# Sigmoid and SiLU through tanh, a power for the root, and two streams for three, in layer 0 of a hybrid recurrent decoder

## The chip, the cores and the metric

The kernel runs on the 8 cores of one Trainium2 chip. Every core takes one prompt of 2048 tokens and a share of 16 of the 128 single-token samples, and does the same work as the others; no data goes between cores. The metric is the time of the slowest core for one execution, in microseconds (us). Engines are named as in the profile: PE (matrix products and transposes), DVE (VectorE), ACT (ScalarE), POOL (GpSimd) and SP (the queue that issues most DMAs).

## The reference, cut to what matters

Layer 0 is changed, layer 1 is not. `setup_inputs()` gives D_MODEL = 1024, SEQ = 2048, 8 prompts and 128 samples.

```python
def rg_lru(x, h0, w_r, b_r, w_i, b_i, lam):              # branch A
    r = sigmoid(x @ w_r + b_r)                           # block-diagonal, 8 blocks of 128
    gi = sigmoid(x @ w_i + b_i)
    log_a = -LRU_C * r * softplus(-lam)
    a = exp(log_a)
    u = sqrt(-expm1(2.0 * log_a)) * (gi * x)
    h = scan(h[t] = a[t] * h[t-1] + u[t])
...
def layer_ab(...):
    a_out = rg_lru(causal_conv(a_x)) * silu(a_gate)
    xbc = silu(causal_conv(b_xbc))                       # x, B, C of branch B
    y = ssd_scan(x, dt, a_neg, B, C) + b_d * x           # chunks of 128 tokens, 2 groups of 512 columns
    y = y * silu(b_z)
    y = y * rsqrt(mean(y * y over a group) + EPS) * b_norm_w
    h = h + concat(a_out, y) @ w_out
    h = h + sigmoid(h @ ple_gate) * (p @ ple_proj)
```

## The kernel before, in words

A core takes its prompt in two passes of 1024 tokens; pass 0 carries the 16 sample columns as well, so that its tiles are 1040 wide and those of pass 1 are 1024. Inside a pass the stages run one behind the other: `phase0` (load and transpose x), `rmsnorm`, `layer0_A` (branch A), `layer0_B` (branch B, group 0 and then group 1), in pass 0 `ssd_samples(0)` and `ssd_samples(1)` for the samples' states, `out_proj`, `ple`, `rmsnorm`, `layer1`, `ple`, `store_out`.

**Order.** Nothing schedules the program: each engine's instructions stand in the order in which the Python code issues them, and an instruction that waits holds up all behind it on its engine. The helpers `act` (L169), `acopy` (L172), `vcopy` (L175), `tt` (L178), `ts` (L182, L183), `stt` (L186), `mm` (L189) and `tp` (L192) record what each tile was last written and read by and put the waits in (`_wait`, L58), so most rows of the profile carry a helper's line and are told apart by their tiles. `run_streams(gens, skew, max_active)` steps up to `max_active` generators in turn, one `yield` each, and lets the next one in when one ends; the order of the work of chunks that run together follows from it.

**Branch A.** `chunk_gen(c)` does 128 of the 1024 channels over all tokens of the pass: projection, convolution (tile `xc`), the gates r and i (`rr`, `gi`), two exponentials (`aa`, `rr`), a square root and two products into `gi`, the scan into `hh`, and, in its last step, the gate projection whose evacuation `ev_g` makes the gate (`rr`) and the product into `mixT`. Eight chunks run through NS_A streams, each with a set of tiles of its own.

**Branch B.** For a group `g` the code issues three weight loads (`wx`, `wbcblk`, `zblk`), runs six `conv_gen` and then eight `ssd_gen(j)`, one for 128 tokens each, through NS_S streams. A chunk ends in `gate_norm_gen`: the z projection into a PSUM bank, the gate `sz`, the product `yy`, its squares, their sum `ssq`, the reciprocal root in `ssq`, the scaled `ynb`, four transposes and the copies into `mixT`. `ssd_samples` ends in the same function with 16 rows (its tiles are `s_yy`, `s_sz`, `s_ssq`).

**Weight loads.** `wload` fetches a block of 1024 x 512 weights (float32 in memory, bf16 in the tile) into the next of five buffers `wb`. The DMA is issued from POOL's queue, since it casts; it waits there until the work that read the buffer last is done. POOL does little else: before, all that stands in its queue behind the set-up is such loads. `out_proj` and `ple` issue their loads when they begin in the code, which is behind all of `layer0_B` and the samples.

Of the kernel before, what the change touches and what calls it, by code (L numbers as in the profile page):

```python
# [7 lines left out]
AF = mybir.ActivationFunctionType  # L8
ALU = mybir.AluOpType
# [6 lines left out]
EPS = 1e-6  # L16
# [7 lines left out]
NS_A = int(_os.environ.get("K_NS_A", "3"))  # L24
NS_S = int(_os.environ.get("K_NS_S", "3"))
# [114 lines left out]
def build_program():  # L140
# [17 lines left out]
    with ExitStack() as es:  # L158
        C = Ctx(nc, es)
        V, S_, G = nc.vector, nc.scalar, nc.gpsimd  # L160
# [75 lines left out]
        VCOL = {}  # L236
# [43 lines left out]

        hb = mk("hb", [128, 64])
# [157 lines left out]
        def layer0_A(ps_i, ncols):  # L439
# [3 lines left out]
            with ExitStack() as esl:  # L443
# [9 lines left out]
                def chunk_gen(c, Bs):  # L453
# [46 lines left out]
                    tt(gi.ap[:, 0:n], gi.ap[:, 0:n], rr.ap[:, 0:n], ALU.mult, [gi.b, rr.b], [gi.b])  # L500
                    tt(gi.ap[:, 0:n], gi.ap[:, 0:n], xc.ap[:, 0:n], ALU.mult, [gi.b, xc.b], [gi.b])
# [169 lines left out]
        def gate_norm_gen(g, xsrc, M, yy, zb, sz, ssq, ynb, col0):  # L671
# [9 lines left out]
            act(ssq.ap[0:M, 1:2], ssq.ap[0:M, 0:1], AF.Ln, [ssq.b], [ssq.b], scale=1.0 / 512.0, bias=EPS)  # L681
            act(ssq.ap[0:M, 1:2], ssq.ap[0:M, 1:2], AF.Exp, [ssq.b], [ssq.b], scale=-0.5)
# [486 lines left out]
```

How the kernel before makes its waits and increments, by code:

```python
    def _wait(self, e, ev):  # L54
        key, h, v = ev
        if self.known[e].get(key, 0) >= v:
            return
        self.eng[e].wait_ge(h, v)
        self.known[e][key] = v
        self.nwait += 1
# [22 lines left out]
    def op(self, e, fn, reads=(), writes=(), inc=True):  # L83
        self._deps(e, reads, writes)
        inst = fn()
        if inc:
            self.cnt[e] += 1
            assert self.cnt[e] < 60000
            inst.then_inc(self.sem[e], 1)
            ev = (e, self.sem[e], self.cnt[e])
        else:
            ev = (e, self.sem[e], self.cnt[e] + 1)
        self._post(ev, reads, writes)
        return inst
# [1 line left out]
    def dma(self, q, out, in_, reads=(), writes=()):  # L96
        self._deps(q, reads, writes)
        i = self.ridx[q] % self.RQ[q]
        self.ridx[q] += 1
        if self.rcnt[q][i] > 0:
            self._wait(q, (f"dma_{q}{i}", self.ring[q][i], self.rcnt[q][i]))
        self.rcnt[q][i] += 16
        assert self.rcnt[q][i] < 60000
        inst = self.eng[q].dma_start(out=out, in_=in_)
        inst.then_inc(self.ring[q][i], 16)
        ev = (f"dma_{q}{i}", self.ring[q][i], self.rcnt[q][i])
        self._post(ev, reads, writes)
```

## Time and the profile before

| | |
|---|---|
| timed runs | 3380.57 and 3402.51 us, median 3391.54 us |
| profiled execution | 3378.27 us, span of its slowest core 3377.0 us (cores 3365.0 to 3377.0) |
| granted TensorE clock, mean of a core | 0.718 to 0.723 of full speed |
| PE busy | 1846.5 us, 55% of the span |
| DVE busy | 1642.9 us, 49% |
| ACT busy | 1303.0 us, 39% |
| POOL busy | 79.7 us, 2% |

Shares of busy time are means over stages that have different limits, so they say little of one stage. The chain of work that ended last, and the stretches of the stages that the diff touches, say more. Branch A runs from 105.7 to 284.5 us in pass 0 and from 1978.0 to 2143.3 us in pass 1. The eight `ssd_gen` of a group take 357.4 to 474.4 us and 516.5 to 634 us in pass 0, 2213.5 to 2331.8 us and 2372 to 2490.2 us in pass 1. The samples' states run from 634 to 809 us.

### The profile page before, as it was taken

To read this page: it belongs to the slowest core of one execution; us is meant where nothing else is said; L and a number is where in the kernel's file an instruction comes from. 1 tells how busy PE (TensorE), PEld (TensorE's weight loads), DVE (VectorE), ACT (ScalarE), POOL (GpSimd) and SP (SyncE) were. 2 spreads that over 40 slices of the span, in tenths; PEclk is the share of its full clock that TensorE was granted. 3 is DMA by queue.
4 is the path that set the end of the run, shared out by engine and by line. 5 is a ranking of instruction groups with operands and counts; after the bars stand their busy time and mean duration, and the time that the engine had idled before them with its cause. 6 is when DMAs were issued, how large, how long until landed. Compare 5 with 4: busy or idle time off the path is not lost.

```text
span 3377.0 us, 34092 instructions; the slowest of 8 cores (3365.0 to 3377.0 us)
## 1 busy us (share of the span) xinstructions
PE 1846.5 (55%) x10054; PEld 924.2 (27%) x10054; DVE 1642.9 (49%) x3185; ACT 1303.0 (39%) x2070; POOL 79.7 (2%) x99
## 2 busy tenths in 40 slices
PE   2557565215754543744445564656567554846584
PEld 2223322112322222322222321332223222323232
DVE  1554546565445456355553445354533445364633
ACT  1544444200334433343342354344433544354522
POOL 1000000000000000000000000000000000000000
PEclk9778676556876755965666787877678776867686
DMA  7013211343544214223133311311033122220102
GB/s 132 4 25 48 26 18 20 77 117 88 73 53 88 63 50 88 38 60 78 38 68 63 98 41 25 50 26 23 9 50 44 13 43 38 38 37 14 32 13 72
DMA packets 190170, 167.25 MB, mean 50 GB/s; under 512 B 7027, under 2 KB 180351, under 8 KB 189670
## 3 DMA queue, kind: packets, MB, share of 16 engines
q0 software_dynamic: 89488, 88.64, 18.5%
q1 hardware_dynamic: 100502, 76.44, 7.7%
q8 instruction: 85, 1.39, 0.2%
q14 instruction: 95, 0.78, 0.1%
HBM read 218.23 MB, written 35.80 MB: 75 GB/s over the span
## 4 chain that ended last, share of the span: by engine, by line
PE 41%; DVE 29%; ACT 13%; issue 11%; DMA 5%; DVEq 1%; ACTq 0%; SPq 0%; POOL 0%; POOLq 0%
PE pb L189 38%; ACT L169 3%; PE pb L192 3%; DVE Sc L186 2%; DVE c_Sbf L182 2%; DVE Sc L182 2%; DVE s_S L186 1%; DVE hs_S0b L186 1%; DVE c_B L879 1%; DVE hs_S0a L186 1%; DVE c_g L178 1%; DVEq L58 1%; DVE hs_lm L178 1%; DVE xnT L186 1%; DVE Wt L178 1%
## 5 line engine op out<-in xcount | busy, mean ns | idle before, releaser
L189 PE MATMUL pb<-xnT,wb 128*128 128x512 bf16 (+1 forms) x3680 | 730.5, 353 | 75.7 <-DVE dgA L182 25.1
L189 PEld LDWEIGHTS pb<-xnT,wb 128*128 128x128 bf16 x3680 | 321.9, 101 | 477.9 <-issue 159.3
L169 ACT ACT_TABLE_LOAD x203 | 260.4, 1283 | 481.4 <-PE pb L189 369.2
L189 PE MATMUL pb<-mixT,wb 128*128 128x512 bf16 (+1 forms) x1280 | 251.3, 357 | 50.3 <-DVE mixT L178 46.6
L189 PE MATMUL pb<-wb,xnT 128*128 128x512 bf16 (+1 forms) x816 | 222.5, 436 | 27.6 <-DVE xnT L186 27.6
L183 DVE TENSOR_SCALAR c_sg<-c_sg,dv 128x1040 f32<-128x1040 f32 (+1 forms) x32 | 26.1, 817 | 418.2 <-ACT c_g L169 417.9
L189 PE MATMUL pb<-c_qt,c_kt 128*128 128x128 bf16 x256 | 38.9, 306 | 255.0 <-ACT c_B L169 227.7
L178 DVE TENSOR_TENSOR hT<-hT,pb 128x512 f32<-128x512 f32 x160 | 93.5, 585 | 158.3 <-PE pb L189 153.9
L189 PEld LDWEIGHTS pb<-mixT,wb 128*128 128x128 bf16 x1280 | 111.6, 101 | 190.7 <-issue 83.0
L189 PEld LDWEIGHTS pb<-wb,xnT 128*128 128x128 bf16 (+1 forms) x816 | 88.0, 109 | 151.4 <-issue 81.1
L189 PE MATMUL pb<-c_qt,c_Sbf 128*128 128x128 bf16 x256 | 68.3, 282 | 110.3 <-DVE c_Sbf L182 110.3
L169 ACT ACTIVATE c_sg<-pb 128x512 f32<-128x512 f32 x160 | 82.5, 516 | 73.7 <-PE pb L189 66.7
L172 ACT CAST vtm<-pb 128x512 bf16<-128x512 f32 x64 | 37.6, 587 | 170.8 <-PE pb L189 170.8
L186 DVE SCALAR_TENSOR_TENSOR Sc<-c_kv,c_sce,Sc 128x128 f32<-128x128 f32 x256 | 90.0, 352 | 27.6 <-DVE Sc L182 1.0
L172 ACT COPY c_g<-pb 128x512 f32<-128x512 f32 x64 | 37.6, 587 | 159.3 <-PE pb L189 159.3
L189 PEld LDWEIGHTS pb<-c_qt,c_kt 128*128 128x128 bf16 x256 | 25.3, 135 | 263.1 <-issue 263.1
L178 DVE TENSOR_TENSOR plesg<-plesg,pb 128x512 f32<-128x512 f32 (+1 forms) x80 | 46.7, 584 | 94.5 <-PE pb L189 91.0
L192 PE MATMUL pb<-identB,ynb 128*128 128x128 bf16 x128 | 17.8, 288 | 135.7 <-DVE ynb L182 130.2
L182 DVE TENSOR_SCALAR Sc<-Sc,c_sce 128x128 f32<-128x128 f32 x256 | 73.4, 287 | 27.7 <-DVE c_Sbf L182 0.3
L169 ACT ACTIVATE c_B<-c_g 128x1024 f32<-128x1024 f32 x64 | 67.3, 1051 | 47.7 <-DVE c_sc L175 47.7
L182 DVE TENSOR_SCALAR c_Sbf<-Sc,c_sce 128x128 bf16<-128x128 f32 x256 | 72.9, 285 | 20.7
L169 ACT ACTIVATE plesg<-pb 128x512 f32<-128x512 f32 (+1 forms) x80 | 41.1, 515 | 97.0 <-PE pb L189 70.7
(255 smaller groups left out, 3316.9 us busy)
## 6 DMA issues: line engine op xcount, KB each, us to landing
wb<-c_w_in POOLq DMA_DIRECT2D x36, 1024.0 KB, 12.3
wb<-ab_w_in POOLq DMA_DIRECT2D x22, 1024.0 KB, 10.8
xin<-xp SPq DMA_DIRECT2D x4, 2048.0 KB, 8.1
wb<-ab_w_out POOLq DMA_DIRECT2D x8, 1024.0 KB, 9.7
wb<-ple_gate POOLq DMA_DIRECT2D x8, 1024.0 KB, 9.6
bss<-s_S SPq DMA_DIRECT2D x8, 1024.0 KB, 5.1
hs_S0a<-sc SPq DMA_DIRECT2D x16, 512.0 KB
hs_S0b<-sc SPq DMA_DIRECT2D x16, 512.0 KB
```

The lines of the kernel that those rows point to most:

```text
L58: self.eng[e].wait_ge(h, v)
L169: return C.op("act", lambda: S_.activation(out=out, in_=in_, func=func, **kw), R, W)
L172: return C.op("act", lambda: S_.copy(out=out, in_=in_), R, W)
L178: return C.op("dve", lambda: V.tensor_tensor(out=out, in0=in0, in1=in1, op=op), R, W)
L182: return C.op("dve", lambda: V.tensor_scalar(out=out, in0=in0, scalar1=s1, scalar2=None, op0=op0), R, W)
L183: return C.op("dve", lambda: V.tensor_scalar(out=out, in0=in0, scalar1=s1, scalar2=s2, op0=op0, op1=op1), R, W)
L186: return C.op("dve", lambda: V.scalar_tensor_tensor(out=out, in0=in0, scalar=scalar, in1=in1, op0=op0, op1=op1), R, W)
L189: return C.op("pe", lambda: nc.tensor.matmul(out, lhsT=lhsT, rhs=rhs, start=start, stop=stop), R, W, inc=True)
L192: return C.op("pe", lambda: nc.tensor.transpose(out, in_, ident), R, W, inc=True)
L879: C.op("dve", lambda: V.tensor_tensor_scan(out=Bc.ap[:, 0:TH], data0=onesF.ap[:, 0:1].to_broadcast([128, TH]), data1=gg.ap[:, 0:TH], initi ...
```

## The change

The sigmoids of branch A's gates are taken as 0.5 + 0.5 tanh(x/2): ACT writes the tanh, and the half and the one go into what reads it, into the scale and the bias of the two exponentials (both are now per-partition pointers into tiles) and into the two products, which become `stt` (the product with `xc` now stands ahead of the one that reads the square root). The two SiLU gates, that of branch A and the z gate of branch B, become a tanh and two `stt`, the second of which reads the projection again from its PSUM bank. The reciprocal root of the group norm, a logarithm and an exponential on ACT, becomes a small `ts` on DVE and a power with the exponent -0.5 on POOL. A tile `dv2` of constants is made at set-up. NS_A and NS_S go from 3 to 2. The SiLU of the convolutions, the sigmoid of `ple` and layer 1 stay as they are.

```diff
@@ -21,8 +21,8 @@
 SKEW_C = int(_os.environ.get("K_SKEW_C", "1"))
 SKEW_S = int(_os.environ.get("K_SKEW_S", "1"))
 SKEW_H = int(_os.environ.get("K_SKEW_H", "1"))
-NS_A = int(_os.environ.get("K_NS_A", "3"))
-NS_S = int(_os.environ.get("K_NS_S", "3"))
+NS_A = int(_os.environ.get("K_NS_A", "2"))
+NS_S = int(_os.environ.get("K_NS_S", "2"))
 NS_H = int(_os.environ.get("K_NS_H", "2"))
 
 
@@ -278,6 +278,12 @@
         ts(dv.ap[:, 32:48], dv.ap[:, 16:32], -1.0, 1.0, ALU.mult, ALU.add, [dv.b], [dv.b])
         ts(dv.ap[:, 48:64], dv.ap[:, 32:48], -1.0, None, ALU.mult, None, [dv.b], [dv.b])
 
+        dv2 = mk("dv2", [128, 32])
+        ts(dv2.ap[:, 0:8], vt.ap[:, VCOL["a_b_r"]:VCOL["a_b_r"] + 8], 0.5, None, ALU.mult, None, [vt.b], [dv2.b])
+        ts(dv2.ap[:, 8:16], vt.ap[:, VCOL["a_b_i"]:VCOL["a_b_i"] + 8], 0.5, None, ALU.mult, None, [vt.b, dv2.b], [dv2.b])
+        ts(dv2.ap[:, 16:24], dv.ap[:, 0:8], 0.5, None, ALU.mult, None, [dv.b, dv2.b], [dv2.b])
+        C.op("dve", lambda: V.memset(dv2.ap[:, 24:25], -0.5), [dv2.b], [dv2.b])
+        C.op("dve", lambda: V.memset(dv2.ap[:, 25:26], 0.5), [dv2.b], [dv2.b])
         hb = mk("hb", [128, 64])
         C.dma("sp", hb.ap[:, 0:16], D["b_dt_bias"].rearrange("(o h) -> o h", o=1).partition_broadcast(128), [], [hb.b])
         C.dma("sp", hb.ap[:, 16:32], D["b_a_log"].rearrange("(o h) -> o h", o=1).partition_broadcast(128), [], [hb.b])
@@ -488,17 +494,17 @@
                     for (t0, tn) in tiles_of(ncols):
                         pb, pbb = bank()
                         mm(pb[:, 0:tn], wr.ap[:, c, :], xcb_ap[:, t0:t0 + tn], True, True, [wr.b, hh.b], [pbb], True)
-                        act(rr.ap[:, t0:t0 + tn], pb[:, 0:tn], AF.Sigmoid, [pbb, vt.b], [rr.b], bias=vcol("a_b_r", c), scale=1.0)
+                        act(rr.ap[:, t0:t0 + tn], pb[:, 0:tn], AF.Tanh, [pbb, dv2.b], [rr.b], bias=dv2.ap[:, c:c + 1], scale=0.5)
                         pb, pbb = bank()
                         mm(pb[:, 0:tn], wi.ap[:, c, :], xcb_ap[:, t0:t0 + tn], True, True, [wi.b, hh.b], [pbb], True)
-                        act(gi.ap[:, t0:t0 + tn], pb[:, 0:tn], AF.Sigmoid, [pbb, vt.b], [gi.b], bias=vcol("a_b_i", c), scale=1.0)
-                    yield
-                    act(aa.ap[:, 0:n], rr.ap[:, 0:n], AF.Exp, [rr.b, dv.b], [aa.b], scale=dv.ap[:, c:c + 1])
-                    act(rr.ap[:, 0:n], rr.ap[:, 0:n], AF.Exp, [rr.b, dv.b], [rr.b], scale=dv.ap[:, 8 + c:9 + c])
+                        act(gi.ap[:, t0:t0 + tn], pb[:, 0:tn], AF.Tanh, [pbb, dv2.b], [gi.b], bias=dv2.ap[:, 8 + c:9 + c], scale=0.5)
+                    yield
+                    act(aa.ap[:, 0:n], rr.ap[:, 0:n], AF.Exp, [rr.b, dv2.b], [aa.b], scale=dv2.ap[:, 16 + c:17 + c], bias=dv2.ap[:, 16 + c:17 + c])
+                    act(rr.ap[:, 0:n], rr.ap[:, 0:n], AF.Exp, [rr.b, dv.b], [rr.b], scale=dv.ap[:, c:c + 1], bias=dv.ap[:, c:c + 1])
                     yield
                     act(rr.ap[:, 0:n], rr.ap[:, 0:n], AF.Sqrt, [rr.b], [rr.b], scale=-1.0, bias=1.0)
-                    tt(gi.ap[:, 0:n], gi.ap[:, 0:n], rr.ap[:, 0:n], ALU.mult, [gi.b, rr.b], [gi.b])
-                    tt(gi.ap[:, 0:n], gi.ap[:, 0:n], xc.ap[:, 0:n], ALU.mult, [gi.b, xc.b], [gi.b])
+                    stt(gi.ap[:, 0:n], gi.ap[:, 0:n], 1.0, xc.ap[:, 0:n], ALU.add, ALU.mult, [gi.b, xc.b], [gi.b])
+                    stt(gi.ap[:, 0:n], gi.ap[:, 0:n], 0.5, rr.ap[:, 0:n], ALU.mult, ALU.mult, [gi.b, rr.b], [gi.b])
                     yield
                     init = 0.0 if ps_i == 0 else hlast.ap[:, c:c + 1]
                     C.op("dve", lambda: V.tensor_tensor_scan(out=hh.ap[:, 0:TH], data0=aa.ap[:, 0:TH], data1=gi.ap[:, 0:TH], initial=init,
@@ -513,8 +519,9 @@
                     wv, wb = blk_g[c // 4]
 
                     def ev_g(pb, pbb, t0, tn):
-                        act(rr.ap[:, t0:t0 + tn], pb[:, 0:tn], AF.Silu, [pbb], [rr.b])
-                        tt(mixT.ap[:, c, t0:t0 + tn], hh.ap[:, t0:t0 + tn], rr.ap[:, t0:t0 + tn], ALU.mult, [hh.b, rr.b], [mixT.b[c]])
+                        act(rr.ap[:, t0:t0 + tn], pb[:, 0:tn], AF.Tanh, [pbb], [rr.b], scale=0.5)
+                        stt(rr.ap[:, t0:t0 + tn], rr.ap[:, t0:t0 + tn], 1.0, hh.ap[:, t0:t0 + tn], ALU.add, ALU.mult, [rr.b, hh.b], [rr.b])
+                        stt(mixT.ap[:, c, t0:t0 + tn], pb[:, 0:tn], 0.5, rr.ap[:, t0:t0 + tn], ALU.mult, ALU.mult, [pbb, rr.b], [mixT.b[c]])
                     proj_fm(wv, wb, (c % 4) * 128, xnT.ap, xnT.b, ncols, ev_g)
                     yield
 
@@ -672,14 +679,16 @@
             pz, pzb = bank()
             for kc in range(8):
                 mm(pz[0:M, :], xsrc[:, kc, :], zb[0][:, kc, :], kc == 0, kc == 7, [xnT.b[kc], zb[1]], [pzb], kc == 7)
-            act(sz.ap[0:M, :], pz[0:M, :], AF.Silu, [pzb], [sz.b])
+            act(sz.ap[0:M, :], pz[0:M, :], AF.Tanh, [pzb], [sz.b], scale=0.5)
             yield
-            tt(yy.ap[0:M, :], yy.ap[0:M, :], sz.ap[0:M, :], ALU.mult, [yy.b, sz.b], [yy.b])
+            stt(yy.ap[0:M, :], sz.ap[0:M, :], 1.0, yy.ap[0:M, :], ALU.add, ALU.mult, [sz.b, yy.b], [yy.b])
+            stt(yy.ap[0:M, :], pz[0:M, :], 0.5, yy.ap[0:M, :], ALU.mult, ALU.mult, [pzb, yy.b], [yy.b])
             act(sz.ap[0:M, :], yy.ap[0:M, :], AF.Square, [yy.b], [sz.b])
             C.op("dve", lambda: V.tensor_reduce(out=ssq.ap[0:M, 0:1], in_=sz.ap[0:M, :], axis=AX.X, op=ALU.add), [sz.b], [ssq.b])
             yield
-            act(ssq.ap[0:M, 1:2], ssq.ap[0:M, 0:1], AF.Ln, [ssq.b], [ssq.b], scale=1.0 / 512.0, bias=EPS)
-            act(ssq.ap[0:M, 1:2], ssq.ap[0:M, 1:2], AF.Exp, [ssq.b], [ssq.b], scale=-0.5)
+            ts(ssq.ap[0:M, 1:2], ssq.ap[0:M, 0:1], 1.0 / 512.0, EPS, ALU.mult, ALU.add, [ssq.b], [ssq.b])
+            C.op("pool", lambda: G.tensor_tensor(out=ssq.ap[0:M, 1:2], in0=ssq.ap[0:M, 1:2], in1=dv2.ap[0:M, 24:25], op=ALU.pow),
+                 [ssq.b, dv2.b], [ssq.b])
             ts(ynb.ap[0:M, :], yy.ap[0:M, :], ssq.ap[0:M, 1:2], None, ALU.mult, None, [yy.b, ssq.b], [ynb.b])
             yield
             pt_, ptb_ = bank()
```

Three places show how the order moves. On POOL in pass 0, from the loads of group 0 to those of `out_proj`; before:

```order
L104 DMA wb_2<-ab_w_in 128x8x512
L104 DMA wb_3<-ab_w_in 128x8x512
L104 DMA wb_4<-ab_w_in 128x8x512
L104 DMA wb_5<-ab_w_in 128x8x512
L104 DMA wb_1<-ab_w_in 128x8x512
L104 DMA wb_2<-ab_w_in 128x8x512
L104 DMA wb_3<-ab_w_in 128x8x512
L104 DMA wb_4<-ab_w_in 128x8x512
L104 DMA wb_5<-ab_w_out 128x8x512
L104 DMA wb_1<-ab_w_out 128x8x512
```

The first three are group 0's (x, BC, z), the next three group 1's, then one each for the two sample groups' z, then the two of `out_proj`. The same stretch of POOL's queue now, where `dv_17` is the program's name for the tile `dv2`:

```order
L104 DMA wb_2<-ab_w_in 128x8x512
L104 DMA wb_3<-ab_w_in 128x8x512
L104 DMA wb_4<-ab_w_in 128x8x512
L690 TENSOR_TENSOR ssq<-ssq,dv_17 128x1 x8
L104 DMA wb_5<-ab_w_in 128x8x512
L104 DMA wb_1<-ab_w_in 128x8x512
L104 DMA wb_2<-ab_w_in 128x8x512
L690 TENSOR_TENSOR ssq<-ssq,dv_17 128x1 x8
L104 DMA wb_3<-ab_w_in 128x8x512
L690 TENSOR_TENSOR s_ssq<-s_ssq,dv_17 16x1
L104 DMA wb_4<-ab_w_in 128x8x512
L690 TENSOR_TENSOR s_ssq<-s_ssq,dv_17 16x1
```

The eight powers of a group stand ahead of the next group's loads, and the samples' powers ahead of the loads behind them; the loads of `out_proj` come next. In pass 1 it is the same without the samples.

On DVE in branch A, pass 0, the last two chunks, from the products behind the square root; before:

```order
L178 TENSOR_TENSOR gi<-gi,rr 128x1040
L178 TENSOR_TENSOR gi<-gi,xc 128x1040
L504 SCALAR_TENSOR_TENSOR hh<-aa,gi 128x1024
L175 COPY hlast<-hh 128x1
L178 TENSOR_TENSOR hh<-aa,sahT 128x16
L178 TENSOR_TENSOR hh<-hh,gi 128x16
L175 COPY ahsT<-hh 128x16
L178 TENSOR_TENSOR gi<-gi,rr 128x1040
L178 TENSOR_TENSOR gi<-gi,xc 128x1040
L178 TENSOR_TENSOR mixT<-hh,rr 128x512 x2
L178 TENSOR_TENSOR mixT<-hh,rr 128x16
```

The same stretch now:

```order
L186 SCALAR_TENSOR_TENSOR gi<-gi,xc 128x1040
L186 SCALAR_TENSOR_TENSOR gi<-gi,rr 128x1040
L510 SCALAR_TENSOR_TENSOR hh<-aa,gi 128x1024
...
L186 SCALAR_TENSOR_TENSOR gi<-gi,xc 128x1040
L186 SCALAR_TENSOR_TENSOR gi<-gi,rr 128x1040
L186 SCALAR_TENSOR_TENSOR rr<-rr,hh 128x512
L186 SCALAR_TENSOR_TENSOR mixT<-pb,rr 128x512
L186 SCALAR_TENSOR_TENSOR rr<-rr,hh 128x512
L186 SCALAR_TENSOR_TENSOR mixT<-pb,rr 128x512
L186 SCALAR_TENSOR_TENSOR rr<-rr,hh 128x16
L186 SCALAR_TENSOR_TENSOR mixT<-pb,rr 128x16
```

The product that needs the root (`rr`) now comes second, and each tile of the gate has two products for one.

On DVE in branch B, the end of the last two chunks of a group; before:

```order
L178 TENSOR_TENSOR Sssm<-ytmp,pb 128x512
L178 TENSOR_TENSOR yy<-yy,sz 128x512
L679 TENSOR_REDUCE ssq<-sz 128x1
L182 TENSOR_SCALAR ynb<-yy,ssq 128x512
L178 TENSOR_TENSOR yy<-yy,sz 128x512
L679 TENSOR_REDUCE ssq<-sz 128x1
L182 TENSOR_SCALAR ynb<-yy,ssq 128x512
```

The same stretch now:

```order
L178 TENSOR_TENSOR Sssm<-ytmp,pb 128x512
L186 SCALAR_TENSOR_TENSOR yy<-sz,yy 128x512
L186 SCALAR_TENSOR_TENSOR yy<-pb,yy 128x512
L687 TENSOR_REDUCE ssq<-sz 128x1
L183 TENSOR_SCALAR ssq<-ssq 128x1
L182 TENSOR_SCALAR ynb<-yy,ssq 128x512
L186 SCALAR_TENSOR_TENSOR yy<-sz,yy 128x512
L186 SCALAR_TENSOR_TENSOR yy<-pb,yy 128x512
L687 TENSOR_REDUCE ssq<-sz 128x1
L183 TENSOR_SCALAR ssq<-ssq 128x1
L182 TENSOR_SCALAR ynb<-yy,ssq 128x512
```

One product per chunk has become two, and a small `ts` stands between the sum and `ynb`, where the power on POOL comes in.

## Rows read from the trace of the kernel before

**Rows 1.** The page's part 4, the chain that ended last, shares by engine

```profile
PE 41%; DVE 29%; ACT 13%; issue 11%; DMA 5%; DVEq 1%; ACTq 0%; SPq 0%; POOL 0%; POOLq 0%
```

**Rows 2.** The page's groups: ACT's table loads (busy us, mean ns | idle before)

```profile
L169 ACT ACT_TABLE_LOAD x203 | 260.4, 1283 | 481.4 <-PE pb L189 369.2
```

**Rows 3.** Windows: us; busy of PE, PEld, DVE, ACT, POOL; PEclk, DMA share, GB/s

```profile
105.70:284.50 178.80, 102.03 (x496) 42.65 (x496) 99.86 (x209) 97.48 (x125) 3.50 (x4) 0.78 0.17 24
357.40:474.40 117.00, 56.65 (x276) 30.23 (x276) 69.74 (x106) 55.11 (x121) 0.88 (x1) 0.60 0.10 12
1978.00:2143.30 165.30, 88.03 (x352) 35.63 (x352) 85.94 (x137) 92.70 (x101) 3.60 (x4) 0.79 0.17 26
```

**Rows 4.** Timeline, DVE in branch A: start, us; ends of the last two chunk groups

```profile
238.35 0.25 DVE L182 TENSOR_SCALAR dgA<-identB,vt 128x128 bf16<-128x128 bf16 x1
...
284.27 0.17 DVE L178 TENSOR_TENSOR mixT<-hh,rr 128x16 bf16<-128x16 f32 x1 [0.45 <-ACT rr L169]
...
2099.94 0.25 DVE L182 TENSOR_SCALAR dgA<-identB,vt 128x128 bf16<-128x128 bf16 x1
...
2142.58 0.69 DVE L178 TENSOR_TENSOR mixT<-hh,rr 128x512 bf16<-128x512 f32 x1 [0.86 <-ACT rr L169]
```

**Rows 5.** Timeline, ACT in branch A of pass 1: a load and its gate

```profile
2133.76 1.28 ACT L169 ACT_TABLE_LOAD   x1
2135.05 0.60 ACT L169 ACTIVATE rr<-pb 128x512 f32<-128x512 f32 x1
```

**Rows 6.** Groups by form: an `stt` of DVE on 128x1024, in layer 1

```profile
L186 DVE SCALAR_TENSOR_TENSOR c_qt<-c_qraw,c_B 128x1024 bf16<-128x1024 bf16 x32 | 38.8, 1213 | 3.8 <-ACT c_B L169 3.8
```

**Rows 7.** Timeline, DVE in group 0 of pass 0: chunk ends

```profile
399.82 0.49 DVE L182 TENSOR_SCALAR ynb<-yy,ssq 128x512 bf16<-128x512 f32 x1 [0.73 <-ACT ssq L169]
...
444.10 0.49 DVE L182 TENSOR_SCALAR ynb<-yy,ssq 128x512 bf16<-128x512 f32 x1 [0.74 <-ACT ssq L169]
...
464.88 0.69 DVE L178 TENSOR_TENSOR Sssm<-ytmp,pb 128x512 f32<-128x512 f32 x1 [1.63 <-PE pb L189]
466.35 0.69 DVE L178 TENSOR_TENSOR yy<-yy,sz 128x512 f32<-128x512 f32 x1 [0.79 <-ACT sz L169]
...
470.58 0.49 DVE L182 TENSOR_SCALAR ynb<-yy,ssq 128x512 bf16<-128x512 f32 x1 [1.98 <-ACT ssq L169]
...
473.92 0.49 DVE L182 TENSOR_SCALAR ynb<-yy,ssq 128x512 bf16<-128x512 f32 x1 [0.73 <-ACT ssq L169]
```

**Rows 8.** Timeline, POOL: two set-up instructions and a load's issue

```profile
0.57 0.10 POOL L141 MEMSET const-bfloat16-1.0<- 128x1 bf16 x1
...
1.41 0.29 POOL L223 TENSOR_SCALAR_AFFINE_SELECT identF<-onesF 128x128 f32<-128x128 f32 x1
...
302.12 0.88 POOL L104 DMA_DIRECT2D wb<-ab_w_in  x1 [33.73 <-PE pb L189]
```

**Rows 9.** Timeline at two boundaries: last root, first product with the next block

```profile
473.30 0.51 ACT L169 ACTIVATE ssq<-ssq 128x1 f32<-128x1 f32 x2
...
474.93 6.22 PE L189 MATMUL pb<-xnT,wb 128*128 128x512 bf16 x23
...
2489.02 0.51 ACT L169 ACTIVATE ssq<-ssq 128x1 f32<-128x1 f32 x2
...
2492.35 7.91 PE L189 MATMUL pb<-mixT,wb 128*128 128x512 bf16 x25 [1.50 <-ACT mixT L169]
```

**Rows 10.** DMA issues: 300-520 us, 2155-2340 us, whole span; last column us to landing

```profile
wb<-ab_w_in POOLq DMA_DIRECT2D x5, 1024.0 KB, 11.1
...
wb<-ab_w_in POOLq DMA_DIRECT2D x3, 1024.0 KB, 7.9
...
wb<-c_w_in POOLq DMA_DIRECT2D x36, 1024.0 KB, 12.3
```

**Rows 11.** The chain that ended last: its waits on DMAs, samples and layer 1

```profile
641.34 9.74 DMA s_S<-sbs
...
921.67 24.52 DMA wb<-c_w_in
```

## The prediction

> **What bounds the kernel now.** I read the chain that ended last first. It lies on PE for 41%, on DVE for 29% and on ACT for 13% [rows 1], so no single engine bounds the program and each stage has to be read for itself. Then the groups: ACT loads activation tables 203 times at 1.28 us, 260 us in all, but most of its idle time before a load ends with PE [rows 2], so many loads are made in waits and their sum is no measure of what they cost. Last the stretches that the diff touches. In branch A no engine is full: PE 102 of 178.8 us, DVE 99.9, ACT 97.5; in pass 1 DVE 85.9 and ACT 92.7 of 165.3 [rows 3]. The group of eight chunks in branch B keeps DVE busy for 69.7 of 117.0 us and ACT for 55.1 [rows 3]. In both the time goes down a chain that hops between engines, so what counts is how many hops and instructions lie on it for each group of chunks that run together, and how many such groups there are. Before, the eight chunks make groups of three, three and two; the rows show the period of either size, and eight chunks in two streams make four pairs.
>
> **Branch A.** The last pair of pass 0 runs from the first `dgA` at 238.35 to the last `mixT` at 284.27 + 0.17, 46.1 us; in pass 1 from 2099.94 to 2142.58 + 0.69, 43.3 us [rows 4]. To these pairs I apply the edits. A pair has 7 table loads before (sigmoid, exponential and root of each chunk, out of step by one round, and the gate). In the changed program as it is compiled it has 4: the exponential behind a root still takes another set than the tanh, so each root costs a load on either side. A load takes 1.28 us and the gate's ACTIVATE begins right behind it, 1.29 us after its start [rows 5], so ACT comes to the gate 3 x 1.28 = 3.85 us earlier. DVE has one more `stt` for each tile of the gate. A product of that size takes 0.69 [rows 4], and ACT and DVE take turns there, since the tile `rr` is tracked as a whole (the last `mixT` waited 0.86 for ACT, rows 4). So 4 x 0.69 = 2.8 and about 4 x 0.15 for handing over, 3.4 us; with the small sample tiles of pass 0 (0.17 each, rows 4) 3.9. Taken off the path is one product per pair, since that with `xc` no longer waits for the root: 1.2, as an `stt` of that shape takes 1.21 [rows 6], which also says that the exchange of `tt` for `stt` costs nothing. Pass 1: -3.85 + 3.4 - 1.2 = -1.7 per pair; pass 0: -1.2. Four pairs and the lead-in of the stage (2.9 and 1.7 us, what the sum of the groups leaves of it) then take 4 x (46.1 - 1.2) + 2.9 = 182.5 for 178.8 and 4 x (43.3 - 1.7) + 1.7 = 168.1 for 165.3: **+6.6 us**, nearly all of it the price of the lost third stream. The ends for this term: if the added products hide altogether, 8 pairs x 3.4 = 27 less; if none of the three loads lay on the path, 8 x 3.85 = 31 more.
>
> The Trainium skill ("ScalarE: Activation LUTs", What ACT_TABLE_LOAD costs) puts a switch of sets at 2.66 us, the load and a drain of nearly its length. By it branch A's 3 loads per pair would be worth 8 us and the term would be some -27 us; the ACTIVATE 1.29 us after the load's start speaks against it.
>
> **Branch B, the chunks.** The period of a group of three is 444.10 - 399.82 = 44.28 us, that of a pair 473.92 - 444.10 = 29.82 [rows 7]: before 2 x 44.28 + 29.82 = 118.4. Edits to the pair's end, first chunk X, then Y: the load ahead of X's gate goes, but DVE was at Y's state until 464.88 + 0.69 = 465.57 and began the gate's product at 466.35 [rows 7], so 0.75 is gained at most. The second product of each chunk adds 0.61 twice (0.69, overlapped by the next). From the sum to `ynb` DVE waited 1.98 us in X (with a load in it) and 0.73 in Y [rows 7]. Now it does a small `ts` (0.17, as the smallest product in rows 4), hands over to POOL and back (2 x 0.14): 0.45 and the power, p. Per pair: -0.75 + 1.22 - 2.71 + 0.90 + 2p = -1.34 + 2p. A group takes 4 x (29.82 - 1.34 + 2p) = 113.9 + 8p, that is -4.5 + 8p against 118.4; the four groups -18 + 32p, near enough. No row shows a power on POOL. Its smallest compute there takes 0.10, a select over 128 columns 0.29, a load's issue 0.88 [rows 8]; I take 0.3, as the two computing rows are nearest, with 0.1 and 0.9 as ends: **-8.0 us**, -15 to +11. At 0.3 three streams' loss is paid by the shorter tail.
>
> **Branch B, the loads behind the powers.** This is the dear part. POOL's queue was empty but for loads, and so each block was fetched tens of us ahead (302.12 us in rows 8 is a load for the next stage, issued when its buffer came free). Now the eight powers of a group stand ahead of the next loads. An engine's queue is in order, so the next group's `wx` cannot be asked for before the last power of this one, and likewise `out_proj`'s first block. PE needs these at once: 474.93 - (473.30 + 0.51) = 1.1 us after the last root of group 0, and 2492.35 - (2489.02 + 0.51) = 2.8 us after that of group 1 [rows 9]. A block took 11.1 us from issue to landing in this stretch of pass 0 and 7.9 in pass 1, with 12.3 as the commonest elsewhere [rows 10]. I take 11.1 for pass 0 and 10.0, between 7.9 and 12.3, for pass 1. Pass 0: group 0 to group 1 11.1 - 1.1 = 10.0; end of the samples to `out_proj` 11.1 - 2.8 = 8.3. Pass 1: 10.0 - 1.1 = 8.9 and 10.0 - 2.8 = 7.2. Together **+34.4 us**; with the lowest landings 30.2, with 12.3 throughout 41.4. The second and third load of a group are needed some 20 us later or more and stay hidden, as do those for the samples' z, which are needed only behind their states.
>
> The Trainium skill ("DMA: Bandwidth & Descriptors", Anatomy of one DMA) gives a load of this kind 2.0 us and its bytes over 436 kB per us, 4.4 us for 1 MB, an estimate by which the four stalls would come to some 10 us and the whole to 3388. The rows' 7.9 to 12.3 decide.
>
> **The rest.** The first of the samples' z loads is moved from group 0's end to group 1's, to just where PE and DVE wait for the samples' states (9.74 us in rows 11): +2, between 0 and 5. The set-up's five tiny instructions, the samples' gates and one load less in `ple`: -1.
>
> **Sum.** 6.6 - 8.0 + 34.4 + 2 - 1 = +34.0 on the profiled execution's 3378.3, so 3412, in round figures **3413 us**: +1.0% of that execution, which lies 0.4% below the median of the runs shown. 2%, about what a measurement of this kernel tells from no change, is 67 us.
>
> **Rivals.** *The power is slow (slower).* POOL would come into the chain of every pair. Without p the sum is 6.6 - 18 + 34.4 + 1 = 24; it passes 67 when 32p is over 43, that is p over 1.35 us, handing over included. At 1.5 us: 3378 + 24 + 48 = 3450. For it: it is no simple operation, and POOL is shown only at fills and selects [rows 8]; against: it works on one element per partition, and those rows are 0.1 to 0.3.
>
> *Every removed load counts, and the rest is free (faster, under 2%).* 203 - 138 = 65 loads at 1.28 [rows 2] are 83 us; with the stalls behind the powers 3378 - 83 + 34 + 1 = 3330, -1.4%. For it: ACT is the busiest engine in branch A of pass 1 [rows 3]. Against: the same rows, where it waits for almost half the time, and the two streams, which have fewer chunks to fill the waits. To be faster by over 2% the stalls would have to be absent as well.
>
> *The loads land late.* A block that shared the DMA engines kept PE for 24.52 us [rows 11]; at that landing each stall grows by 13 to 14 us: 3378 + 34 + 56 = 3468. For it: all cores ask in the same places. Against: in those places little else is fetched (a DMA share of 0.10, rows 3).
>
> *The powers don't hold up the loads*, because the blocks arrive in time in some other way: 3378 + 0 = 3378, within 2% as well. Against: the order of POOL's queue as printed.
>
> **How the numbers follow.** The forecast has 0.65, the slow power 0.14, all loads counted 0.10, late loads 0.04, no stalls 0.07. The range has to take branch A's term from -20 to +38, p from 0.1 to 0.9 and the stalls from 30 to 41, not all at their ends together, and reach into the rivals: 3360 to 3455 leaves out most of the 3330 case and half of the slow power's. Slower by over 2% (above 3446): the late loads, most of the slow power, and a little of the forecast: 0.17. Faster by over 2% (below 3311): 0.04. Within: 0.79.
>
> **What would show it.** Right: 138 table loads; PE waiting 7 to 10 us for a DMA into `wb` where group 1 and `out_proj` begin, in both passes; POOL with 34 TENSOR_TENSOR of some 0.3 us; pairs of 44.9 and 41.6 us in branch A and 29.1 us in branch B. Wrong: a power of over 1 us, pairs of branch A well off these, no waits at the four boundaries, or a chunk group of branch B whose chain has turned to POOL.

## The result, and the profile after

The changed kernel takes 3442.8 us in the median of 11 runs (lowest 3439.9) against 3381.1 us of the kernel before (lowest 3378.5): a ratio of 1.0184, with a 95% interval from 1.0159 to 1.0208. It is slower, by 61 us, at the edge of what the forecast called "within 2%". The forecast was 3413 us, +34, in a range from 3360 to 3455: the direction and the mechanism held, the size came out at almost twice the forecast.

The profiled execution took 3470.4 us (span 3469.1, cores from 3415.6), 0.8% above the median of the runs, since two cores lost 24 and 28 us from layer 1 of pass 1 on, which the diff doesn't touch; the rows of layer 0 below are from stretches ahead of that. In every series some runs lie far above the rest, and the ratios leave them out. The page's chain by engine, and the group of table loads (answers to rows 1 and 2):

```profile
PE 42%; DVE 30%; issue 10%; ACT 10%; DMA 6%; DVEq 1%; POOL 1%; ACTq 0%; SPq 0%; POOLq 0%
...
L169 ACT ACT_TABLE_LOAD x138 | 177.1, 1283 | 293.3 <-PE pb L189 253.2
```

The change does what it says: 138 loads for 203, 83 us less of ACT's work, and ACT's share of the chain falls from 13% to 10%. The program is 61 us longer all the same. Branch A in both passes by windows (answer to rows 3, columns as there):

```profile
106.30:292.50 186.20, 97.28 (x496) 41.92 (x496) 112.52 (x233) 82.69 (x113) 3.50 (x4) 0.77 0.17 23
...
2017.90:2186.60 168.70, 85.62 (x352) 35.21 (x352) 97.48 (x152) 77.67 (x89) 3.60 (x4) 0.78 0.16 25
```

ACT's work falls by 15 us in each pass (97.5 to 82.7 and 92.7 to 77.7), DVE's rises by 12, and the stage is 7.4 and 3.4 us longer. The end of a group of branch B, here group 0 of pass 0, by the timeline (answer to rows 7 and 9):

```profile
455.30 0.49 DVE L182 TENSOR_SCALAR ynb<-yy,ssq 128x512 bf16<-128x512 f32 x1 [0.80 <-POOL ssq L690]
...
476.07 0.69 DVE L178 TENSOR_TENSOR Sssm<-ytmp,pb 128x512 f32<-128x512 f32 x1 [1.63 <-PE pb L189]
476.68 0.69 DVE L186 SCALAR_TENSOR_TENSOR yy<-sz,yy 128x512 f32<-128x512 f32 x1
477.47 0.69 DVE L186 SCALAR_TENSOR_TENSOR yy<-pb,yy 128x512 f32<-128x512 f32 x1
...
480.13 0.55 POOL L690 TENSOR_TENSOR ssq<-ssq,dv 128x1 f32<-128x1 f32 x1 [24.93 <-DVE ssq L183]
480.79 0.48 DVE L182 TENSOR_SCALAR ynb<-yy,ssq 128x512 bf16<-128x512 f32 x1 [0.80 <-POOL ssq L690]
...
484.64 0.55 POOL L690 TENSOR_TENSOR ssq<-ssq,dv 128x1 f32<-128x1 f32 x1 [3.96 <-DVE ssq L183]
485.19 2.81 POOL L104 DMA_DIRECT2D wb<-ab_w_in  x3
485.29 0.49 DVE L182 TENSOR_SCALAR ynb<-yy,ssq 128x512 bf16<-128x512 f32 x1 [0.80 <-POOL ssq L690]
...
497.80 0.59 PE L189 MATMUL pb<-xnT,wb 128*128 128x512 bf16 x1 [11.29 <-DMA wb<-ab_w_in]
```

Three things are to be seen. The gate's product (476.68) now starts as soon as DVE has done the state `Sssm`: the removed load is gone from the path, and DVE's own queue has taken its place. The second product follows the first at 0.79 us, since it needs its result and waits for it (the helpers let an engine wait for its own results too, all but PE), not at the 0.61 of two independent ones (476.07 to 476.68). And the loads of group 1 go out at 485.19, in the instant in which the eighth power ends, and PE has its first product with the new block at 497.80, after a wait of 11.29 us. PE's waits for weight blocks, 480 to 900 us and 2370 to 2570 us (us in total, times, longest):

```profile
PE pb L189 <- DMA wb<-ab_w_out: 13.0, 1, 13.0
PE pb L189 <- DMA wb<-ab_w_in: 11.3, 1, 11.3
...
PE pb L189 <- DMA wb<-ab_w_out: 10.4, 1, 10.4
PE pb L189 <- DMA wb<-ab_w_in: 7.0, 1, 7.0
```

These are the four boundaries of the forecast, 41.7 us together, and 33 to 45 us on the eight cores. In the kernel before PE waited for no weight block there ([rows 9] has two of the four).

### The profile page after: what moved, and what is told of

It reads as the page before. It is cut to its first block, busy times and chain, and to the rows that moved or that the text cites. A ratio compares the mean times of both kernels' runs of the same rounds, so it can differ in the third digit from the quotient of the medians.

```text
span 3469.1 us, 34323 instructions; the slowest of 8 cores (3415.6 to 3469.1 us)
## 1 busy us (share of the span) xinstructions
PE 1881.4 (54%) x10054; PEld 931.8 (27%) x10054; DVE 1699.1 (49%) x3298; ACT 1207.9 (35%) x1937; POOL 99.2 (3%) x133
## 4 chain that ended last, share of the span: by engine, by line
PE 42%; DVE 30%; issue 10%; ACT 10%; DMA 6%; DVEq 1%; POOL 1%; ACTq 0%; SPq 0%; POOLq 0%
PE pb L189 39%; PE pb L192 3%; DVE Sc L186 2%; DVE c_Sbf L182 2%; DVE Sc L182 2%; DVE s_S L186 1%; DVE hs_S0b L186 1%; DVE c_B L888 1%; DVE yy L186 1%; ACT L169 1%; DVEq L58 1%; DVE hs_S0a L186 1%; DVE c_g L178 1%; DVE hs_lm L178 1%; DVE xnT L186 1%
## 5 line engine op out<-in xcount | busy, mean ns | idle before, releaser
L189 PE MATMUL pb<-mixT,wb 128*128 128x512 bf16 (+1 forms) x1280 | 259.1, 365 | 69.7 <-DVE mixT L186 36.9
L189 PE MATMUL pb<-wb,xnT 128*128 128x512 bf16 (+1 forms) x816 | 232.6, 451 | 27.8 <-DVE xnT L186 27.8
L189 PE MATMUL pb<-ax,dgA 128*128 128x512 bf16 x128 | 40.3, 471 | 104.8 <-DVE tailA L175 60.4
```

The lines of the kernel that those rows point to most:

```text
L189: return C.op("pe", lambda: nc.tensor.matmul(out, lhsT=lhsT, rhs=rhs, start=start, stop=stop), R, W, inc=True)
```

## The experiments

The theory at the outset: most of the loss is the order on POOL's queue. The first rival: it is the lost third stream, and the waits on loads would be filled by something else if they went. The second: it is the power itself in the chain of every chunk. A third came up with the results: the products that stand on DVE for the removed table loads. Times are given as the ratio to the kernel before in the same series, with its interval, and as the lowest run, by which I compare the experiments with one another (the kernel before: 3378.5 to 3380.3 in all series).

**Loads ahead of the powers.** The loads of group 1, of the samples' z and of `out_proj` are issued behind the convolutions of the group before them:

```diff
...
                     run_streams([conv_gen(i, csets[i % 2]) for i in range(6)], skew=SKEW_C)
+                    if g == 0:
+                        ahead["g1"] = bload(1)
+                    else:
+                        if has_s:
+                            for gs in range(2):
+                                ahead["z", gs] = wload(Win, 8, 2048 + 512 * gs, 512)
+                        Wo = D["ab_w_out"][1024:2048, :]
+                        ahead["out"] = [wload(Wo, 8, 0, 512), wload(Wo, 8, 512, 512)]
...
```

`bload(1)` is the three `wload` of group 1, and what is put into `ahead` is taken out where the block was loaded until now.

> The changed kernel, but the weight loads of group 1, of the samples' z and of the output projection stand on POOL's queue ahead of the powers of the group before (issued behind the convolutions of the group). If the order of POOL's queue is the cause of most of the loss, the four waits of PE for a weight block (11.3, 13.0, 7.0 and 10.4 us in the changed kernel's profile, 42 in all) go: some 3400 us, 1.2% under the changed kernel. If what is lost is the third stream, the time stays within 10 us of 3442, since something else would be late in the place of the loads. If the power itself is the cause, it stays at 3442 as well.

Measured: 1.0037 (1.0008 to 1.0066), lowest 3396.2, which is 43.7 us under the changed kernel. POOL's timeline of this run, the last load of group 1 and the first powers of group 0:

```profile
350.73 0.88 POOL L104 DMA_DIRECT2D wb<-ab_w_in  x1 [23.86 <-PE pb L189]
390.60 0.57 POOL L701 TENSOR_TENSOR ssq<-ssq,dv 128x1 f32<-128x1 f32 x1 [38.99 <-DVE ssq L183]
```

The last of group 1's three blocks is asked for some 135 us before that group begins, and no wait for a weight block is left between 440 and 860 us. The queue theory is confirmed, for 43.7 of the 61 us: the waits were 41.7 us, and nothing else was late in their place.

**The root on ACT.** POOL's power goes, the two ACT instructions of before come back:

```diff
-            ts(ssq.ap[0:M, 1:2], ssq.ap[0:M, 0:1], 1.0 / 512.0, EPS, ALU.mult, ALU.add, [ssq.b], [ssq.b])
-            C.op("pool", lambda: G.tensor_tensor(out=ssq.ap[0:M, 1:2], ..., op=ALU.pow), ...)
+            act(ssq.ap[0:M, 1:2], ssq.ap[0:M, 0:1], AF.Ln, [ssq.b], [ssq.b], scale=1.0 / 512.0, bias=EPS)
+            act(ssq.ap[0:M, 1:2], ssq.ap[0:M, 1:2], AF.Exp, [ssq.b], [ssq.b], scale=-0.5)
```

> The changed kernel with the reciprocal root on ACT again (logarithm and exponential, as before), so POOL has no powers and its loads run ahead. By the queue theory the 42 us of waits go here too, against 2 more table loads in each pair: 3400 to 3410, about as in the run with the loads ahead. If the power's own length in the chain (0.55 us and two handovers for each of 32 chunks) were the cause, this run would be faster than the run with the loads ahead by 10 us or more.

Measured: 1.0085 (1.005 to 1.012), lowest 3416.2, 20 us above the run with the loads ahead. The loads run ahead here too, so the difference is the root alone. DVE's timeline, the end of two pairs:

```profile
428.67 0.49 DVE L182 TENSOR_SCALAR ynb<-yy,ssq 128x512 bf16<-128x512 f32 x1 [0.73 <-ACT ssq L169]
455.93 0.49 DVE L182 TENSOR_SCALAR ynb<-yy,ssq 128x512 bf16<-128x512 f32 x1 [1.98 <-ACT ssq L169]
460.06 0.49 DVE L182 TENSOR_SCALAR ynb<-yy,ssq 128x512 bf16<-128x512 f32 x1 [0.73 <-ACT ssq L169]
```

The pair's period is 31.39 us, against 485.29 - 455.30 = 29.99 with the power on POOL: 1.4 us for each of 16 pairs, 22 us. The table load ahead of the logarithm is back on the path (the wait of 1.98). So the power is a gain, not the cause, and the second rival falls; I had expected the two runs about level.

**Two powers.** Each power is made twice, the first result unread.

```diff
+            C.op("pool", lambda: G.tensor_tensor(out=ssq.ap[0:M, 0:1], in0=ssq.ap[0:M, 1:2], in1=dv2.ap[0:M, 24:25], op=ALU.pow), ...)
             C.op("pool", lambda: G.tensor_tensor(out=ssq.ap[0:M, 1:2], in0=ssq.ap[0:M, 1:2], in1=dv2.ap[0:M, 24:25], op=ALU.pow), ...)
```

> The changed kernel with every power on POOL made twice (the first result goes to a column that nothing reads). If the power lies in the chain of all 32 chunks, 34 more of them at 0.55 us cost 17 to 19 us: 3460. If it is hidden, in half of the chunks or all, 0 to 9: 3442 to 3451.

Measured: 1.0204 (1.0136 to 1.0273), lowest 3457.0, 17 us above the changed kernel. DVE's waits for the power, first the changed kernel's:

```profile
DVE ynb L182 <- POOL ssq L690: 26.7, 32, 1.5
```

and with two powers:

```profile
DVE ynb L182 <- POOL ssq L692: 48.8, 32, 1.9
```

22 us more of DVE's waits in 32 chunks, 17 of them in the time: the power lies in the chain. One costs 0.55 us and the chain pays for it in full.

**Three streams.** NS_A and NS_S back to 3. The tile `dv2` takes 128 bytes of each partition, and the third set of branch B's tiles has no room beside it, so the constants go into tiles that are there: the halved biases in place in `vt`, the halved decay into the columns of `dv` that nothing else reads any more, the exponent into `hb`.

```diff
-NS_A = int(_os.environ.get("K_NS_A", "2"))
-NS_S = int(_os.environ.get("K_NS_S", "2"))
+NS_A = int(_os.environ.get("K_NS_A", "3"))
+NS_S = int(_os.environ.get("K_NS_S", "3"))
...
-        dv2 = mk("dv2", [128, 32])
```

> The changed kernel with three streams in both branches again (its constants go into tiles that are there already, since the third set does not fit beside dv2). The four waits stay. From the periods of before, pairs for triples cost 8.5 + 9.6 us in branch A and 4 x 0.9 in branch B, 22 in all, so the queue theory gives 3420. If the streams were the main cause it would come to 3380 to 3395.

Measured: 1.0108 (1.0055 to 1.0161), lowest 3412.9, 27 us under the changed kernel. The exponent was written into `hb` ahead of the set-up's DMAs into that tile, so these waited for DVE, and branch A began at 111.6 to 117.5 us on the cores of this run and the next, for 104.0 to 106.5 in the kernel before. **Three streams and the loads ahead** is both edits together:

> Three streams and the loads ahead of the powers: the edits of the activations alone, with POOL's power. Both theories give back what they claim: 3442 - 42 - 22 = 3378, level with the kernel before. Clearly under 3365 would say that the removed table loads do pay once the rest is out of the way; over 3395 that the edits themselves cost time, by the second product of every gate.

Measured: 0.9963 (0.9935 to 0.9992), lowest 3369.4. With the same late start, it is under the kernel before already. The two steps add up: loads ahead give 43.7 us with two streams and 43.4 with three.

**A clean start.** The exponent is written behind those DMAs.

> Three streams and the loads ahead, but the constant for the power is written behind the set-up's DMAs and not ahead of them (in the run before it made the DMAs of the set-up wait and put the start of branch A 8 to 10 us back). 3362, 0.6% under the kernel before: what the removed table loads are worth once neither the streams nor the loads are paid for. If the later start was not the cause, 3371 again.

Measured: 0.994 (0.9889 to 0.999), lowest 3357.2. Near the forecast, 12 us under the run before it; 39 us under the two-stream run with the loads ahead. So the third stream is worth 39 us in the changed kernel, nearly as much as the loads.

**The kernel before with two streams.**

```diff
-NS_A = int(_os.environ.get("K_NS_A", "3"))
-NS_S = int(_os.environ.get("K_NS_S", "3"))
+NS_A = int(_os.environ.get("K_NS_A", "2"))
+NS_S = int(_os.environ.get("K_NS_S", "2"))
```

> The kernel before with two streams in both branches, nothing else changed. From its own periods (46.1 and 43.3 us a pair in branch A, 29.8 in branch B) it should lose 8.5 + 9.6 + 3.6 = 22 us: 3403. The run with three streams and loads ahead against the run with loads ahead alone gave 28 us with 8 to 10 of a later start in it, so the streams may be worth 35 to 40 in the changed kernel; if that holds for the kernel before as well, this run comes to 3416 to 3421, and if the loss by streams grows with the edits, to 3403.

Measured: 1.005 (1.001 to 1.009), lowest 3399.3, 20 us above the kernel before. The 22 worked out from its periods were right for that kernel; in the changed kernel the same step costs 39. The reason stands in the periods: a group of three takes 44.28 us before [rows 7] and 42.05 in the run with the clean start (below), while a pair takes 29.82 and 29.99. The edits shorten a group of three by 2.2 us and a pair not at all, so whoever drops to pairs drops what branch B had gained, some 18 us in eight groups of three. In branch A there is no such growth: the step costs about 18 us in the kernel before (by this run's windows of 189.7 and 173.9 us on one core, 19.5) and 14 in the changed kernel (186.2 and 168.7 us for 179.2 and 161.6).

**The z gate as a SiLU again.** In the clean run with three streams, the gate of branch B is one SiLU and one product, as before the change.

```diff
-            act(sz.ap[0:M, :], pz[0:M, :], AF.Tanh, [pzb], [sz.b], scale=0.5)
+            act(sz.ap[0:M, :], pz[0:M, :], AF.Silu, [pzb], [sz.b])
...
-            stt(yy.ap[0:M, :], sz.ap[0:M, :], 1.0, yy.ap[0:M, :], ALU.add, ALU.mult, [sz.b, yy.b], [yy.b])
-            stt(yy.ap[0:M, :], pz[0:M, :], 0.5, yy.ap[0:M, :], ALU.mult, ALU.mult, [pzb, yy.b], [yy.b])
+            tt(yy.ap[0:M, :], yy.ap[0:M, :], sz.ap[0:M, :], ALU.mult, [yy.b, sz.b], [yy.b])
```

> As the run with three streams, the loads ahead and a clean start, but the z gate of branch B is a SiLU on ACT and one product again (the root stays a power on POOL). If the second product on DVE eats what the removed table loads of branch B give, this run is level with that one, 3357 to 3367; if the loads are worth more than the product, it is slower by 5 to 15 us; if the products cost more, faster by 5 or more.

Measured: 0.9834 (0.9751 to 0.9917), lowest 3333.8: 23 us faster, though it makes 157 loads for 138. The last steps of two groups of three and of the pair behind them on DVE, with the tanh:

```profile
394.43 0.49 DVE L182 TENSOR_SCALAR ynb<-yy,ssq 128x512 bf16<-128x512 f32 x1 [0.80 <-POOL ssq L698]
...
398.94 0.49 DVE L182 TENSOR_SCALAR ynb<-yy,ssq 128x512 bf16<-128x512 f32 x1 [0.80 <-POOL ssq L698]
...
440.99 0.49 DVE L182 TENSOR_SCALAR ynb<-yy,ssq 128x512 bf16<-128x512 f32 x1 [0.80 <-POOL ssq L698]
...
471.10 0.49 DVE L182 TENSOR_SCALAR ynb<-yy,ssq 128x512 bf16<-128x512 f32 x1 [0.80 <-POOL ssq L698]
```

and with the SiLU:

```profile
395.10 0.48 DVE L182 TENSOR_SCALAR ynb<-yy,ssq 128x512 bf16<-128x512 f32 x1 [0.80 <-POOL ssq L697]
...
398.81 0.48 DVE L182 TENSOR_SCALAR ynb<-yy,ssq 128x512 bf16<-128x512 f32 x1 [0.80 <-POOL ssq L697]
...
438.72 0.49 DVE L182 TENSOR_SCALAR ynb<-yy,ssq 128x512 bf16<-128x512 f32 x1 [0.80 <-POOL ssq L697]
...
468.62 0.48 DVE L182 TENSOR_SCALAR ynb<-yy,ssq 128x512 bf16<-128x512 f32 x1 [0.80 <-POOL ssq L697]
```

From one chunk's `ynb` to the next it is 4.51 us with the second product and 3.71 without, 0.80 apart, as the second follows the first by 0.79; from group to group 42.05 and 39.91. The z gate's tanh costs 2.1 us a group of three, 17 of the 23 us in eight of them; in the pair the two are about level (30.11 here, 29.5 to 30.1 in the four groups, and 29.90). It also shows what the power is worth with three streams, since in branch B only the root now differs from the kernel before: a group of three takes 39.91 us for 44.28 [rows 7], 35 us in eight of them, a pair 29.90 for 29.82.

**Both gates as SiLU.** Branch A's `ev_g` is SiLU and one product as well. What stays of the change is the tanh of the r and i gates with the products around the root, and the power on POOL.

```diff
-                        act(rr.ap[:, t0:t0 + tn], pb[:, 0:tn], AF.Tanh, [pbb], [rr.b], scale=0.5)
-                        stt(rr.ap[:, t0:t0 + tn], ..., 1.0, hh.ap[:, t0:t0 + tn], ALU.add, ALU.mult, [rr.b, hh.b], [rr.b])
-                        stt(mixT.ap[:, c, t0:t0 + tn], pb[:, 0:tn], 0.5, rr.ap[:, t0:t0 + tn], ALU.mult, ALU.mult, ...)
+                        act(rr.ap[:, t0:t0 + tn], pb[:, 0:tn], AF.Silu, [pbb], [rr.b])
+                        tt(mixT.ap[:, c, t0:t0 + tn], hh.ap[:, t0:t0 + tn], rr.ap[:, t0:t0 + tn], ALU.mult, [hh.b, rr.b], [mixT.b[c]])
```

> As the run with the SiLU of the z gate kept, and now branch A's gate is a SiLU with one product again too; of the change there stay the tanh of the r and i gates, the products beside the root and the power on POOL. If the second products on DVE are what the gates cost in branch A as well, this is 5 to 15 us under that run: 3320 to 3330. If branch A's gate gains as much by its table load as it loses by the product, 3334 again; if the SiLU's own table set costs more loads on the path, 3340 or over.

Measured: 0.9824 (0.9779 to 0.9869), lowest 3316.4: 1.8% faster than the kernel before and the best of all, 17 us under the run with branch A's tanh (10 to 11 by the 3322.7 to 3323.6 of three of its runs). Branch A by windows, with the tanh in `ev_g` (the clean run with three streams):

```profile
106.90:286.10 179.20, 101.75 (x496) 43.00 (x496) 111.95 (x233) 82.64 (x113) 3.50 (x4) 0.78 0.20 24
1974.60:2136.20 161.60, 84.40 (x352) 34.73 (x352) 96.41 (x152) 77.58 (x89) 3.59 (x4) 0.80 0.17 26
```

and with the SiLU:

```profile
108.70:277.70 169.00, 103.96 (x496) 43.57 (x496) 99.25 (x209) 87.94 (x117) 3.50 (x4) 0.77 0.18 25
1953.80:2109.20 155.40, 86.50 (x352) 35.37 (x352) 85.38 (x136) 83.17 (x93) 3.59 (x4) 0.81 0.18 27
```

ACT has 5 us more to do in a pass and DVE 11 to 13 less, and the stage is 10.2 and 6.2 us shorter: 9.8 and 9.9 under the kernel before [rows 3].

**Branch A's edits alone.** The kernel before, three streams, with all of the change in branch A and none in branch B.

> Of the whole change only branch A's edits (tanh for the sigmoids and for the SiLU, the products to match), three streams, branch B and its root as before, POOL without powers. By the stage times of the run with three clean streams branch A gains 0 to 1 us in pass 0 and 4 in pass 1: 3376 for 3381, no more than 0.2%. If 24 removed loads at 1.28 us counted in full it would be 31 us: 3350.

Measured: lowest 3379.4 beside 3379.7 for the kernel before in the same series, with too few runs for an interval. Level, where the 24 loads removed in the stage in both passes would be 31 us. By the windows of this run its branch A, which begins up to 4 us later on a core than in the kernel before, takes 179.3 and 161.6 us: but for 3.7 us in pass 1, what the gates' tanh gains `ev_g` gives back.

## Why the prediction was right, and where its sizes were off

**The mechanism** was as forecast: the removed loads lay mostly beside other work, the two streams cost, and the four waits behind the powers were the largest term. Taking one step after the other, lowest run to lowest: loads ahead 43.7 us, third stream 39.0, z gate 23.5, branch A's gate 17.3 (10 to 11 by three of that run's executions), in all 123.5, and what then is left of the change is 62.1 us under the kernel before. The difference is the 61.4 us that the change lost. (In another order the steps would have other sizes, as the streams show: 20 us in the kernel before, 39 here.)

**Loads behind the powers.** Forecast +34.4 by four stalls of 10.0, 8.3, 8.9 and 7.2, each the landing less what passed before between the last root and PE's first product with the new block. In the same terms they came to 11.5, 10.8, 7.2 and 8.9, together 38.5. The chain that ended last at the four boundaries of the changed kernel (start, length: a block from its issue to its landing, then PE's products with it):

```profile
485.19 12.47 DMA wb<-ab_w_in
497.80 6.37 PE pb L189 x23
...
833.93 13.82 DMA wb<-ab_w_out
847.89 31.04 PE pb L189 x192
...
2376.57 8.20 DMA wb<-ab_w_in
2384.91 6.46 PE pb L189 x16
...
2544.04 11.59 DMA wb<-ab_w_out
2555.76 32.23 PE pb L189 x128
```

and the timeline at the end of the samples before:

```profile
805.86 0.20 ACT L169 ACTIVATE s_ssq<-s_ssq 16x1 f32<-16x1 f32 x1 [0.37 <-ACT s_ssq L169]
...
809.18 3.15 PE L189 MATMUL pb<-mixT,wb 128*128 128x512 bf16 x7 [2.14 <-issue]
```

From the last power's end, where the block is issued, to the product it is 14.0 us at the end of the samples and 11.7 at that of pass 1's group 1, where 3.1 and 2.8 passed before; at the start of group 1 it is 12.6 us in pass 0 and 8.3 in pass 1, for 1.1 each. (PE's waits come to more, 41.7, as it was idle ahead of `out_proj` before too, for 2.1 and 1.5 us.) So the gaps were read rightly, and the landings missed to both sides: in the order of the forecast 12.5, 13.8, 8.2 and 11.6 us from issue to landing, for the 11.1, 11.1, 10.0 and 10.0 taken. Those of `out_proj`'s blocks I had taken from `ab_w_in`; the page has, before and then in the changed kernel,

```profile
wb<-ab_w_out POOLq DMA_DIRECT2D x8, 1024.0 KB, 9.7
```

```profile
wb<-ab_w_out POOLq DMA_DIRECT2D x8, 1024.0 KB, 13.5
```

**Branch B's chunks** are the term that was off most: -8.0 forecast. Two sizes in the pair were set too well. The power took 0.55 us for 0.3 taken (within the bounds of 0.1 and 0.9). The second product takes 0.79 behind the first and not 0.61: I had priced it as an independent instruction, and it reads what the first writes. With these two, -1.34 + 2p becomes -1.34 + 1.1 + 0.36 = +0.1, and the measured pair is 29.99 for 29.82. (The load taken off X's gate gave 0.86 us, a little over the 0.75 allowed: its product starts 1.47 us behind `Sssm` before, 0.61 now.) A group is then 4 x 29.99 = 120.0 for 118.4, four groups +6, where -8 was forecast.

**Branch A**: +6.6 forecast, +7.4 and +3.4 by the windows of the profiled core, on the others 4 to 9 and 2 to 4. The pairs came out as worked out: 44.9 and 41.6 us were forecast and, from the first scan of a pair to that of the next, core 1 reads 45.7, 44.7 and 44.9 in pass 0 and 41.7, 41.6 and 40.8 in pass 1. But the sum hid that the term had two large parts of opposite sign: the tanh of the r and i gates is worth 20 us in both passes with three streams, and `ev_g`'s tanh eats 16 of them. I had both as one -1.7 per pair and did not see that the one could be had without the other.

**The rest.** The collision at the samples' states (+2) came true. DVE's two waits for the states between 630 and 850 us, before and then in the changed kernel:

```profile
DVE s_S L186 <- DMA s_S<-sbs: 13.7, 2, 7.2
```

```profile
DVE s_S L186 <- DMA s_S<-sbs: 15.7, 2, 7.9
```

On the eight cores they are 11.6 to 14.1 us before and 12.2 to 18.1 in the changed kernel, and with the loads ahead they are back at 8.3 to 13.2. The stage as a whole, from the last `ynb` to `out_proj`'s first product, takes 174 to 176 us before, 184 to 193 in the changed kernel, of which 8 to 12 are the stall counted above, and 173 to 177 with the loads ahead. With the stalls at 38.5, the collision at 2, branch B at +6 and branch A at +11 the terms come to 57 or 58 of the 61 us; what is left is of the size of layer 1's 2 us below. With the loads ahead stalls and collision were both gone, 40 us of the 43.7 by these rows; the other 3 stay open.

**The rivals.** That every removed load counts is refuted by the run with the z gate's SiLU, which makes 19 loads more than its neighbour and is 23 us faster; and the 1.29 us from a load to the ACTIVATE behind it [rows 5] held at every load in the profiles of both kernels. The slow power stays under its point of 1.35 us, at 0.80 with the handovers. That the powers might not hold up the loads is refuted by the timeline above. The late loads came true in a small way, at `out_proj`.

## What to carry to other kernels

A queue that only issues loads is a prefetcher; the first computation put into it that waits for data turns a load behind it that is needed at once into a wait of nearly its landing time, 7 to 13 us here, so issue the loads ahead of it in the code, which cost nothing here. An instruction taken off one engine is worth only what its neighbours on the path don't take up: count what replaces it on the engine that is late next, and count a second dependent instruction at its full latency. And when a change bundles several edits, run them apart: of four activation edits here two gained 55 to 62 us together and two lost 34 to 41.

## What the runs showed of the hardware

A power of 128x1 on POOL takes 0.55 us, and DVE gets the result 0.80 us after it would have been free: 0.25 us for two handovers. That is less than one table load (1.28 us) plus the two ACT instructions it replaced (0.51): moving the root to POOL is worth 1.4 us a pair with the tanh in the z gate; with the SiLU there it is worth 4.4 us a group of three and nothing in a pair.

Two products on DVE of 128x512 start 0.79 us apart where the second waits for the first's result, 0.61 where it does not, at the same 0.69 us each.

One thing stays open. Layer 1, whose code is untouched, takes some 2 us more in pass 0 in the changed kernel. From the first copy into `vtm` of its second head group to that of its fourth it is 447 to 449 us on the eight cores in the changed kernel, in the run with the loads ahead and in the run with branch A's edits alone, and 444 to 447 in the kernel before and in the run with the clean start. By windows on core 1 a stretch that lies mostly in this one reads, in the kernel before and then in the changed one:

```profile
1212.00:1603.90 391.90, 199.09 (x1321) 105.87 (x1322) 201.32 (x441) 143.06 (x222) 8.73 (x10) 0.67 0.34 69
```

```profile
1249.70:1643.70 394.00, 199.96 (x1321) 106.19 (x1322) 201.35 (x441) 143.06 (x222) 8.73 (x10) 0.67 0.33 69
```

ACT and DVE do the same work in both, PE is busy for 0.9 us longer at the same granted clock of 0.67 in this rounding, and the rest is waiting. No run here tells what sets it.
